# Mixer of a hybrid decoder step: 512-token segments, samples with the last segment, x split one segment ahead, outputs in the next unit

## The chip, the cores and the metric

The kernel runs on one core of one Trainium2 chip. The metric is device microseconds of one execution: the median of three runs before the change is 2094.01 us (2091.96 to 2094.44). TensorE is PE in the rows (its weight loads PEld), VectorE DVE, ScalarE ACT, GpSimd POOL and SyncE SP. An engine takes its instructions in order; where one waits for a semaphore, all behind it on that engine wait too.

## The reference, cut to what matters

One layer of a decoder for 2048 prompt tokens and 8 samples of 8 tokens, all fp32. The change is in the mixer:

```
u = x * (1.0 + scale1) + shift1
p = u @ w_in                      # 1024 x 3584
cb, cc, cv, q, f, i, g = split(p) # 7 parts of 512 columns
y_conv = cb * conv3(cc * cv)      # short causal convolution
f_gate = lb + (1 - lb) * sigmoid(f);  k = (1 - lb) * sigmoid(-f)
S_t = f_gate * S_(t-1) + k_t i_t^T;   o_t = q_t S_t    # 4 heads of 128
y_rec = o * rsqrt(mean(o^2) + eps) * gnorm_w * silu(g)
mix = concat(y_conv, y_rec) @ w_out
```

After it come the output projection with a LayerNorm, the routing, the experts and a last LayerNorm, which the change leaves as they are.

## The kernel before

`modulation_phase` multiplies the condition vectors with `w_mod`, which SP loads in ten chunks of 2 MB into a ring of four (`w_ring`), and makes masks. `mixer_phase` walks over 4 segments of 512 prompt tokens and 16 sample tokens, 528 columns, and in each over 4 heads: 16 **units**, written once inside two loops of the hardware.

A segment begins by turning its rows of x into columns. For each of 8 blocks k, PE transposes four 128x128 tiles and a strip of 16 sample rows into a half of PSUM that the projections use too (`pr[k % 2]`, L600, L601), ACT scales and shifts them (L481, L484, tile `u_f`), and DVE makes the two parts of a split into reduced-precision words (`u_hi` L771, `u_lo` L773). The projections need both parts of all 8 blocks.

A unit is seven projections of 1024 x 128 weights (L619): f, q, i, g, cb, cc, cv. Each is 8 blocks by 3 products (`w_hi u_hi`, `w_hi u_lo`, `w_lo u_hi`) by two halves of 264 columns, so 48 matmuls. A weight tile is loaded by SP (`load_tile`, ring of 4), split by ACT (`split_hi`, L458) and DVE (`split_lo`, L738). Between the projections PE does the recurrence of the same unit: transposes of v after project(2) (L640), scores by seven levels (`first_scores`, `mid_scores`, `last_scores`), `outputs` after project(5), and after project(6) transposes of the normalised output (L722). Some names: T is used below for the start of the first sigmoid of a unit (ACT L494), right behind project(0). DVE then computes the gates (L781 to L787), the query levels (L792 to L803), while POOL computes the key levels (L555, L556).

One PSUM bank, `pt`, holds in turn four things of a unit: the transposed v, the transposed k, the states' increments, and the transposed output. PE's next write waits on `pt_free`, which counts the readers: ACT or DVE after each of the first three, and DVE's `y_rec` product (L917) after the fourth. That product is the last of DVE's work in the unit. POOL stores y_conv, y_rec and the sample state (L563 to L573), and loads the rows of x of the next segment (`load_segment`).

The sample tokens ride along in every unit: small matmuls L676 to L680 and L694 to L697, and their own DVE and ACT instructions.

Of the kernel before, what the change touches and what calls it, by code (L numbers as in the profile page):

```python
# [67 lines left out]
WS = 4  # L68

# [16 lines left out]


def load_segment(eng, io, keep, seg):

    eng.dma_start(keep["x_rows"][:, :, :], io["x_prompt"][0, bass.ds(seg * SP_TOK, SP_TOK), :]  # L90
                  .rearrange("(t p) d -> p t d", p=P)).then_inc(keep["x_in"], 16)
    eng.dma_start(keep["xs_rows"][:, :], io["x_sample"].rearrange("b l d -> (b l) d")[bass.ds(seg * SS_TOK, SS_TOK), :]).then_inc(keep["x_in"], 16)


def modulation_phase(nc, io, keep, scr):
# [8 lines left out]
    with ExitStack() as ctx:  # L104
# [14 lines left out]
        blk_idx = sb("blk_idx", [P, NCH * CH // 2], I32)  # L119
# [3 lines left out]
        blk_f = sb("blk_f", [P, NCH * CH // 2])  # L123
# [15 lines left out]
        with nc.Block() as block:  # L139
            @block.sync  # L140
            def _(sp):
                sp.dma_start(c_rows[0:1, :], io["c_prompt"]).then_inc(c_in, 16)
                sp.dma_start(c_rows[1:NROW, :], io["c_sample"]).then_inc(c_in, 16)
                for c in range(NCHUNK):
                    if c >= WR:
                        sp.wait_ge(prod, c - WR + 1)
                    sp.dma_start(w_ring[:, c % WR], wv[:, :, c * 512:(c + 1) * 512]).then_inc(w_in[c % WR], 16)
                for j in range(2):
                    sp.dma_start(keep["w_raw"][:, j], io["w_in"][0].rearrange("(k p) n -> p k n", p=P)[:, :, UNIT_COLS[j]:UNIT_COLS[j] + P]).then_inc(keep["raw_in"][j], 16)
# [25 lines left out]
            def _(pool):  # L175
# [23 lines left out]
                                   base=0, pattern=[[-DEC_L, SB]], channel_multiplier=1)  # L199
# [6 lines left out]
                                   base=DEC_L - 1, pattern=[[DEC_L, SB]], channel_multiplier=-1).then_inc(idx_rdy, 1)  # L206


                for l in range(LEVELS):
                    h, nb = 1 << l, CH >> (l + 1)  # L210
                    if l:
                        pool.wait_ge(modT_ps, l + 1)
                    pool.iota(blk_idx[:, :].rearrange("p (c b h) -> p c b h", c=NCH, b=nb),
                              pattern=[[0, NCH], [2, nb], [0, h]], base=0, channel_multiplier=0).then_inc(idx_rdy, 1)
                pool.wait_ge(prod, WR)
                load_segment(pool, io, keep, 0)
# [111 lines left out]
def mixer_phase(nc, io, keep, scr, outs):  # L328
    ident, modT, head_par = keep["ident"], keep["modT"], keep["head_par"]
    lmask, ident_i, A, A_s = keep["lmask"], keep["ident_i"], keep["A"], keep["A_s"]  # L330
    x_rows, xs_rows, w_raw, x_in, raw_in = (keep[n] for n in ("x_rows", "xs_rows", "w_raw", "x_in", "raw_in"))
    state, conv_carry, conv_state_s, bmask = keep["state"], keep["conv_carry"], keep["conv_state_s"], keep["bmask"]
    with ExitStack() as ctx:
# [3 lines left out]
        seg_mod = sb("seg_mod", [P, 2 * KT, SB])  # L337
        u_f = sb("u_f", [P, 2, TS])
# [4 lines left out]
        par = sb("par", [P, 6])  # L343
        f_sig = sb("f_sig", [P, TS])
        k_sig = sb("k_sig", [P, TS])
        q_sig = sb("q_sig", [P, TS])
        g_sig = sb("g_sig", [P, TS])
        vT = sb("vT", [P, TS])
        cbs = sb("cbs", [P, TS])
        ccs = sb("ccs", [P, TS])  # L350
        q0 = sb("q0", [P, TS])
        ql = sb("ql", [P, LEVELS + 1, TS])
        kl = sb("kl", [P, LEVELS + 1, TS])
        wl0 = sb("wl0", [P, TS])
# [12 lines left out]
        o_sq = sb("o_sq", [P, NCH + 1, P])
        o_n = sb("o_n", [P, NCH + 1, P])
# [12 lines left out]
        tick = keep["tick"]  # L381
        s0_in = sem("s0_in")
# [4 lines left out]
        xT_ps, u_act, u_rdy = sem("xT_ps"), sem("u_act"), sem("u_rdy")  # L387
        ev = sem("act_evac")
        gates = sem("gates")
        q_lev, k_lev = sem("q_lev"), sem("k_lev")  # L390
        hg = sem("hg_ps")
        tok_rdy = sem("tok_rdy")
        a_rdy = sem("a_rdy")
        s_rdy = sem("s_rdy")
        smsk = sem("smsk")
        o_evac = sem("o_evac")
        o_mean, o_rs, o_nrm = sem("o_mean"), sem("o_rs"), sem("o_nrm")
        yc_rdy, yr_rdy, s1_rdy = sem("yc_rdy"), sem("yr_rdy"), sem("s1_rdy")
        stored, os_evac = sem("stored"), sem("os_evac")
# [3 lines left out]
        HG = 13  # L403
        (VT_, DIAG, L01, KT_, L23, L45, L6, SA, DS, DSS, O_, OT, OST) = range(1, HG + 1)
        lag = [j - 3 if j >= WS else (j - 2 if j < NT - WS else -3) for j in range(NT)]
        RC = 4

        def raw_count(j, u):

            s = j % WS  # L410
            uses = len([t for t in range(NT) if t % WS == s])
            return 16 * uses * u + 16 * (j // WS + 1)


        wl_n = [TS >> l if l <= SLEVELS else SP_TOK >> l for l in range(LEVELS + 1)]
        wl_at = [0, 0]
        for l in range(2, LEVELS + 1):
            wl_at.append(wl_at[-1] + wl_n[l - 1])
        assert wl_at[-1] + wl_n[-1] <= TS

        def decay(l, n):

            return wl0[:, 0:n] if l == 0 else wl[:, wl_at[l]:wl_at[l] + n]
# [1629 lines left out]
```

## Time and profile before

| stage | from to, us | what |
|---|---|---|
| modulation | 0 to 76 | `w_mod` streams in |
| mixer | 76 to 1062 | four segments, each a start and four units |
| output projection, routing | 1062 to 1420 | |
| experts, last norm | 1420 to 2093 | |
| span | 2092.9 | |
| profiled execution's own time | 2094.56 | |

PE is busy 1842.9 us of the span (88%), DVE 56%, ACT 29%, POOL 30%. In the mixer PE is the engine that has almost no gaps within a unit; its gaps stand at the segment starts. Durations of matmuls overlap, since they are pipelined, so a matmul's cost is read from start to start.

### The profile page before, as it was taken

The page shows a single profiled execution, that of the slowest core. Times are in us where ns is not written, and L with a number is a line of the kernel's source. Part 1 is how long each engine was busy: PE and PEld are TensorE (multiplying, and loading weights), DVE is VectorE, ACT ScalarE, POOL GpSimd, SP SyncE. Part 2 cuts the span into 40 slices and gives each one's busy share as a digit, 9 for nine tenths or more (in the row PEclk, how much of TensorE's full clock was granted, in tenths as well). Part 3 has the DMA queues.
Part 4 walks back from the last instruction along what each step waited for, and adds up shares of the span by engine and source line. Part 5 has one row for each costly group of instructions (what it writes and reads, how often), then busy time and mean ns, then how long its engine had stood idle before and what let it go on. Part 6 is the DMA issues. An engine that isn't in the chain of part 4 may idle for free. (4 is left out here: it accounts for less than half of the span.)

```text
span 2092.9 us, 35878 instructions
## 1 busy us (share of the span) xinstructions
PE 1842.9 (88%) x11244; PEld 1505.6 (72%) x11245; DVE 1167.8 (56%) x1928; ACT 616.2 (29%) x832; POOL 618.6 (30%) x773
## 2 busy tenths in 40 slices
PE   5699998999899998999968999346999999999685
PEld 1399997999889997999957888214666666666431
DVE  3366666666656664666647766522455433355188
ACT  0322223222222223222221111202456443455233
POOL 1022222211222220222215444272344322234245
PEclk8799998999989998999989999667999999999897
DMA  9622222222232222232165443544899956689495
GB/s 358 207 61 86 86 75 77 85 86 86 73 96 84 82 69 65 60 86 81 50 216 183 154 160 111 185 129 151 283 323 353 350 205 225 201 279 326 158 402 195
DMA packets 276929, 342.15 MB, mean 163 GB/s; under 512 B 18007, under 2 KB 225880, under 8 KB 274444
## 3 DMA queue, kind: packets, MB, share of 16 engines
q1 hardware_dynamic: 247196, 265.01, 39.1%
q0 software_dynamic: 24592, 75.28, 9.9%
q10 hardware_dynamic: 5106, 1.42, 0.4%
q8 instruction: 18, 0.29, 0.1%
q14 instruction: 17, 0.14, 0.0%
HBM read 277.12 MB, written 64.55 MB: 163 GB/s over the span
## 5 line engine op out<-in xcount | busy, mean ns | idle before, releaser
L619 PE MATMUL pr<-u_hi,w_hi 128*128 128x264 f32 x1792 | 377.3, 292 | 17.2 <-DVE u_lo L773 12.9
L619 PE MATMUL pr<-u_lo,w_hi 128*128 128x264 f32 x1792 | 367.9, 287 | 0.0
L619 PE MATMUL pr<-u_hi,w_lo 128*128 128x264 f32 x1792 | 367.7, 287 | 0.0
L619 PEld LDWEIGHTS pr<-u_hi,w_hi 128*128 128x128 f32 x1792 | 282.0, 191 | 18.8 <-issue 13.3
L619 PEld LDWEIGHTS pr<-u_lo,w_hi 128*128 128x128 f32 x1792 | 281.6, 191 | 0.0
L619 PEld LDWEIGHTS pr<-u_hi,w_lo 128*128 128x128 f32 x1792 | 280.6, 191 | 0.0
L1262 DVE TENSOR_TENSOR w_gu_lo<-w_gu_raw,w_gu_hi (+1 forms) x64 | 146.3, 2290 | 144.1 <-ACT w_gu_hi L1255 143.2
L738 DVE TENSOR_TENSOR w_lo<-w_raw,w_hi 128x1024 fp32r<-128x1024 f32 x114 | 139.5, 1236 | 94.8 <-ACT w_hi L458 91.3
L1793 PE MATMUL py<-w_dn_w,hhT 128*128 x400 | 184.8, 604 | 3.0 <-DMA w_dn_w<-in_w_e_down 2.3
L1770 PE MATMUL ph<-w_gu_hi,x_hi 128*128 (+1 forms) x408 | 176.7, 433 | 11.5 <-DVE x_lo L1727 10.8
L1770 PE MATMUL ph<-w_gu_hi,x_lo 128*128 (+1 forms) x408 | 160.7, 394 | 0.0
L1770 PE MATMUL ph<-w_gu_lo,x_hi 128*128 (+1 forms) x408 | 160.2, 393 | 0.0
L560 POOL TENSOR_TENSOR o_r<-o_ms,neg_half 128x5 f32<-128x5 f32 x16 | 19.2, 1197 | 474.8 <-DVE o_ms L887 474.8
L458 ACT ACTIVATE w_hi<-w_raw 128x1024 fp32r<-128x1024 f32 x114 | 119.9, 1053 | 67.2 <-PE pr L619 57.2
L1793 PEld LDWEIGHTS py<-w_dn_w,hhT 128*128 128x128 f32 x400 | 71.9, 189 | 84.9 <-issue 84.9
L1255 ACT ACTIVATE w_gu_hi<-w_gu_raw (+1 forms) x64 | 121.9, 1907 | 24.9 <-issue 13.4
L555 POOL TENSOR_TENSOR kl<-kl,wl 128x256 f32<-128x256 f32 (+1 forms) x112 | 83.4, 745 | 144.8 <-DVEq L783 57.2
L1770 PEld LDWEIGHTS ph<-w_gu_hi,x_hi 128*128 128x128 f32 x408 | 77.5, 190 | 46.7 <-issue 32.1
L632 PE MATMUL pa<-ql,kl 128*128 128x64 f32 (+1 forms) x992 | 109.8, 262 | 0.0
L632 PEld LDWEIGHTS pa<-ql,kl 128*128 128x128 f32 (+1 forms) x992 | 107.5, 182 | 0.0
L1922 PE MATMUL ps_y<-y_t,ident 128*128 128x512 f32 (+1 forms) x136 | 73.2, 692 | 34.5 <-DVE zw L1931 18.4
L1125 PE MATMUL pm<-wo_hi,y_hi 128*128 128x512 f32 (+1 forms) x272 | 89.8, 412 | 13.8 <-DVE wo_lo L1184 13.6
(332 smaller groups left out, 3042.0 us busy)
## 6 DMA issues: line engine op xcount, KB each, us to landing
w_raw<-in_w_in SPq DMA_DIRECT2D x114, 512.0 KB, 4.0
w_gu_raw<-in_w_e_gate SPq DMA_DIRECT2D x32, 1024.0 KB
w_gu_raw<-in_w_e_up SPq DMA_DIRECT2D x32, 1024.0 KB
w_dn_w<-in_w_e_down SPq DMA_DIRECT2D x32, 1024.0 KB
w_ring<-in_w_mod SPq DMA_DIRECT2D x10, 2048.0 KB, 20.6
y_t<-y_scratch SPq DMA_DIRECT2D x16, 1024.0 KB, 7.6
x_rows<-in_x_prompt POOLq DMA_DIRECT2D x4, 2048.0 KB, 8.3
y_raw<-y_scratch SPq DMA_DIRECT2D x16, 512.0 KB, 5.0
```

The lines of the kernel that those rows point to most:

```text
L458: act.activation(w_hi[:, j % WS], w_raw[:, j % WS], ACT.Copy).then_inc(hi_done, 1)
L555: pool.tensor_tensor(dst[:, :, 0, :], src[:, :, 0, :], wr, ALU.mult)
L560: pool.tensor_tensor(o_r[:, :], o_ms[:, :], keep["neg_half"][:, 0:NCH + 1], ALU.pow).then_inc(o_rs, 1)
L619: last = pe.matmul(pr[j % 2][:, a * 512:a * 512 + HALF], w[:, s, k, :], x[:, k, a * HALF:(a + 1) * HALF], start=(k == 0 and n == 0), stop= ...
L632: last = pe.matmul(out[0:tok, col + c * tok // 2:col + (c + 1) * tok // 2], kl[:, l, t0:t0 + tok], right, start=True, stop=True)
L738: dve.tensor_tensor(w_lo[:, j % WS], w_raw[:, j % WS], w_hi[:, j % WS].bitcast(F32), ALU.subtract).then_inc(lo_done, 1)
L1125: last = pe.matmul(pm[t % 2][0:n, hf * 512:(hf + 1) * 512], a[:, s, k, 0:n], w[:, k, hf * 512:(hf + 1) * 512], start=(k == 0 and m == 0), ...
L1255: act.activation(w_slot(keep["gu_hi"], s, lo, hi), w_slot(keep["gu_raw"], r, lo, hi), ACT.Copy).then_inc(keep["gu_h"], 1)
L1262: dve.tensor_tensor(w_slot(keep["gu_lo"], s, lo, hi), w_slot(keep["gu_raw"], r, lo, hi), w_slot(keep["gu_hi"], s, lo, hi).bitcast(F32), AL ...
L1770: last = pe.matmul(ph[:, :], x[:, k, :], w_slot(w, s, k * GU, (k + 1) * GU), start=(k == 0 and m == 0), stop=(k == KT - 1 and m == 2))
L1793: last = pe.matmul(py[:, hf * 512:(hf + 1) * 512], hhT[:, k, :], w_slot(dn_w, s_down, at, at + 512), start=(k == 0), stop=(k == KD - 1))
L1922: last = pe.matmul(ps_y[t % 2][0:n, hf * 512:(hf + 1) * 512], keep["ident"][0:n, 0:n], y2[0:n, s, k, hf * 512:(hf + 1) * 512], start=(k == ...
```

## The change

- The mixer is written out unit by unit, without hardware loops.
- Prompt segments stay at 512 tokens, but the samples leave them: all 64 sample tokens ride with the last segment. Units 0 to 11 have 512 columns, in one matmul instead of two (24 matmuls in a projection); units 12 to 15 have 576, in two halves of 288.
- The split x has two buffers (`ua`, `ub`). The columns of the next segment are transposed two blocks a unit, inside project(1) and project(2), and split by ACT (`convert`, now the high part too) and DVE (`low_u`). x comes by columns in 256 KB loads (`x_cols`, ring of 3) on SP's queue; the first three are issued in the modulation phase, behind the `w_mod` chunks. The load of x's rows by POOL in that phase is gone.
- The raw weight ring has 3 places instead of 4. SP also stores y and the sample state, between its loads; POOL issues no DMA in the mixer.
- The outputs of a unit move into the next one: `outputs(u - 1)` inside project(u, 0), the output's transposes inside project(u, 2), mean square and scaling on DVE before and after the next unit's gates, and the y_rec product (`recurrent_out`) behind the next unit's query levels. v's transposes stand inside project(u, 3) instead of in front of it.

The core of the diff; lines of "..." mark what is left out:

```diff
...
-                pool.wait_ge(prod, WR)
-                load_segment(pool, io, keep, 0)
...
+                for k in range(XR):
+                    sp.dma_start(keep["x_cols"][:, k], io["x_prompt"][0].rearrange("(t p) d -> p t d", p=P)[:, 0:XT, k * P:(k + 1) * P]).then_inc(keep["x_in"][k], 16)
...
-        u_hi = sb("u_hi", [P, KT, TS], F32R)
-        u_lo = sb("u_lo", [P, KT, TS], F32R)
...
+        ub_hi = sb("ub_hi", [P, KT, TW], F32R)
+        ub_lo = sb("ub_lo", [P, KT, TW], F32R)
...
+            ua_hi = early.enter_context(nc.sbuf_tensor("ua_hi", [P, KT, SP_TOK], F32R))
+            ua_lo = early.enter_context(nc.sbuf_tensor("ua_lo", [P, KT, SP_TOK], F32R))
...
+                def load_w(n):
+                    u, j = n // NT, n % NT
+                    sp.wait_ge(lo_done, n - WRAW + 1)
+                    col = (u % HEADS) * P + UNIT_COLS[j]
+                    sp.dma_start(w_raw[:, n % WRAW], wv[:, :, col:col + P]).then_inc(raw_in[n % WRAW], 16)
+
+                def load_x(q):
+                    s, k = q // KT, q % KT
+                    sp.wait_ge(xT_ps, q - XR + 1)
+                    sp.dma_start(x_cols[:, q % XR], xv[:, s * XT:(s + 1) * XT, k * P:(k + 1) * P]).then_inc(x_in[q % XR], 16)
...
+                def store_rec(u):
+                    s, h = u // HEADS, u % HEADS
+                    if samples(u):
+                        sp.wait_ge(s1_rdy, u - FIRST_S + 1)
+                        sp.dma_start(outs[5][0, :, h, :, :].rearrange("b k v -> k b v"), s1[:, :, :]).then_inc(s1_out, 16)
+                    sp.wait_ge(yr_rdy, u + 1)
+                    sp.dma_start(scr["y"][HEADS + h, :, s * SP_TOK:(s + 1) * SP_TOK], y_rec[:, 0:SP_TOK]).then_inc(yr_out, 16)
+                    if samples(u):
+                        sp.dma_start(scr["y"][HEADS + h, :, SEQ:NTOK], y_rec[:, SP_TOK:TW]).then_inc(yr_out, 16)
...
+                def convert(q):
+                    s, k = q // KT, q % KT
+                    act.wait_ge(xT_ps, q + 1)
+                    if q >= 2:
+                        act.wait_ge(u_rdy, q - 1)
+                    act.activation(u_f[:, q % 2, :], pr[q % 2][:, 512:1024], ACT.Identity,
+                                   bias=modT[:, k, 0:1], scale=modT[:, KT + k, 0:1]).then_inc(xT_free[q % 2], 1)
...
+                    act.activation(u_hi[s % 2][:, k, 0:SP_TOK], u_f[:, q % 2, :], ACT.Copy).then_inc(u_act, 1)
...
-                        project(0)
-                        project(1)
-                        project(2)
-                        v_transposes()
-                        project(3)
-                        first_scores()
-                        project(4, mid_scores)
-                        last_scores()
-                        project(5)
-                        outputs()
-                        project(6)
...
+                    project(u, 0, (lambda: outputs(u - 1)) if u else None)
+                    project(u, 1, lambda: between_1(u))
+                    project(u, 2, lambda: between_2(u))
+                    if u == FIRST_S - 1:
+                        transpose_samples()
+                    project(u, 3, lambda: v_transposes(u))
+                    first_scores(u)
+                    project(u, 4, lambda: mid_scores(u))
+                    last_scores(u)
+                    project(u, 5)
+                    project(u, 6)
...
+                        for m, (w, x) in enumerate(((w_hi, hi), (w_hi, lo), (w_lo, hi))):
+                            for a in range(2 if samples(u) else 1):
+                                c = HW_ if samples(u) else SP_TOK
+                                last = pe.matmul(pr[n % 2][:, a * 512:a * 512 + c], w[:, n % WS, k, :],
+                                                 x[:, k, a * c:(a + 1) * c],
+                                                 start=(k == 0 and m == 0), stop=(k == KT - 1 and m == 2))
...
+                def v_transposes(u):
+                    pe.wait_ge(ev, 6 * u + 3)
+                    pe.wait_ge(pt_free, 4 * u)
+                    for c in range(NCH):
+                        last = pe.transpose(pt[:, c * P:(c + 1) * P], vT[:, c * P:(c + 1) * P], ident[:, :])
+                    last.then_inc(hg, 1)
...
+                def out_transposes(u):
+                    pe.wait_ge(o_nrm, u + 1)
+                    pe.wait_ge(pt_free, 4 * u + 3)
+                    for c in range(NCH):
+                        last = pe.transpose(pt[:, c * P:(c + 1) * P], o_sq[:, c, :], ident[:, :])
+                    last.then_inc(hg, 1)
...
+                def between_1(u):
+                    if u < FIRST_S:
+                        transpose_x(KT * (u // HEADS + 1) + 2 * (u % HEADS))
+
+                def between_2(u):
+                    if u:
+                        out_transposes(u - 1)
+                    if u < FIRST_S:
+                        transpose_x(KT * (u // HEADS + 1) + 2 * (u % HEADS) + 1)
...
-                        dve.wait_ge(hg, HG * u + OST)
-                        dve.tensor_tensor(y_rec[:, 0:SP_TOK], pt[:, :], gg[:, 0:SP_TOK], ALU.mult).then_inc(pt_free, 1)
-                        dve.tensor_tensor(y_rec[:, SP_TOK:TS], pa[1][:, 0:SS_TOK], gg[:, SP_TOK:TS], ALU.mult).then_inc(pa_free[1], 1)
-                        dve.drain().then_inc(yr_rdy, 1)
...
+                def recurrent_out(u):
+                    dve.wait_ge(hg, hg_at[u, "OT"])
+                    if u:
+                        dve.wait_ge(yr_out, 16 * (u + extra(u)))
+                    dve.tensor_tensor(y_rec[:, 0:SP_TOK], pt[:, :], gg[:, 0:SP_TOK], ALU.mult).then_inc(pt_free, 1)
...
+                    q = KT * (u // HEADS + 1) + 2 * (u % HEADS)
+                    if u < FIRST_S:
+                        low_u(q)
+                    split_lo(n + 4)
+                    if u:
+                        recurrent_out(u - 1)
+                    if u < FIRST_S:
+                        low_u(q + 1)
+                    split_lo(n + 5)
...
```

In the changed code the other readers of `pt` add to `pt_free` as before: ACT after v and k, DVE after the increments.

The order of DVE, at the end of a unit before (y_rec is the output product, cy and y_conv the convolution):

```order
L912 COPY conv_carry<-cvv 128x2
L913 COPY conv_state_s<-cvv 128x4
L914 TENSOR_TENSOR y_conv<-cy,cbs 128x528
L916 REGISTER_ALU
L917 TENSOR_TENSOR y_rec<-pt,gg 128x512 [waits hg_ps]
L918 TENSOR_TENSOR y_rec<-pa,gg 128x16
L774 REGISTER_ALU
L774 COMPARE_AND_BRANCH
```

and of the changed kernel, the end of the query levels `ql` of a unit and what follows (`ub_lo` the split of x, `w_lo` that of a weight, y_rec that of the unit before):

```order
L979 TENSOR_TENSOR ql<-ql,wl 128x8x32
L980 COPY ql<-ql 128x8x32
L979 TENSOR_TENSOR ql<-ql,wl 128x4x64
L980 COPY ql<-ql 128x4x64
L831 TENSOR_TENSOR ub_lo<-u_f,ub_hi 128x512 [waits u_act]
L826 TENSOR_TENSOR w_lo<-w_raw,w_hi 128x1024 [waits hi_done]
L891 TENSOR_TENSOR y_rec<-pt,gg 128x512 [waits yr_out,hg_ps]
L831 TENSOR_TENSOR ub_lo<-u_f,ub_hi 128x512 [waits u_act]
L826 TENSOR_TENSOR w_lo<-w_raw,w_hi 128x1024 [waits hi_done]
L1002 SCALAR_TENSOR_TENSOR gg<-pr,head_par,gg 128x512 [waits act_evac]
```

The y_rec product moved from the end of its own unit to a place behind the seven query levels, one part of x and one weight of the next unit.

The order of PE before, at v's transposes between project(2) and project(3) (`pt<-ident,vT`):

```order
L619 MATMUL pr<-u_hi,w_lo 128x264 x2
L637 ISA
L638 ISA [waits act_evac]
L640 MATMUL pt<-ident,vT 128x128 [waits pt_free]
L640 MATMUL pt<-ident,vT 128x128 x3
L611 REGISTER_ALU
L615 REGISTER_ALU [waits lo_done]
L619 MATMUL pr<-u_hi,w_hi 128x264 [waits pr_free1]
L619 MATMUL pr<-u_hi,w_hi 128x264
```

and of the changed kernel, first the middle of project(2), where the output of the unit before is transposed into `pt`, then the middle of project(3) of the same unit, where v is:

```order
L678 MATMUL pr<-ua_lo,w_hi 128x512
L678 MATMUL pr<-ua_hi,w_lo 128x512
L783 MATMUL pt<-ident,o_sq 128x128 [waits pt_free,o_nrm]
L783 MATMUL pt<-ident,o_sq 128x128 x3
L651 MATMUL pr<-ident,x_cols 128x128 [waits xT_free1,x_in2]
L651 MATMUL pr<-ident,x_cols 128x128 x3
L678 MATMUL pr<-ua_hi,w_hi 128x512
```

```order
L678 MATMUL pr<-ua_hi,w_hi 128x512
L678 MATMUL pr<-ua_lo,w_hi 128x512
L678 MATMUL pr<-ua_hi,w_lo 128x512
L703 MATMUL pt<-ident,vT 128x128 [waits pt_free,act_evac]
L703 MATMUL pt<-ident,vT 128x128 x3
L678 MATMUL pr<-ua_hi,w_hi 128x512
L678 MATMUL pr<-ua_lo,w_hi 128x512
```

The output's transposes and x's now stand inside project(2), and v's transposes, 24 projection matmuls later, wait for `pt_free` once more.

## Rows read from the trace of the kernel before

**Rows 1.** timeline of ACT (start, length in us): first sigmoid, units 2, 3
```profile
215.21 0.61 ACT L494 ACTIVATE f_sig<-pr 128x528 f32<-128x528 f32 x1 [6.09 <-PE pr L619]
...
271.29 0.61 ACT L494 ACTIVATE f_sig<-pr 128x528 f32<-128x528 f32 x1 [6.12 <-PE pr L619]
```

**Rows 2.** timeline of PE: a segment's end, the next one's start
```profile
320.06 0.60 PE L722 MATMUL pt<-ident,o_n 128*128 128x128 f32 x4
...
321.18 0.66 PE L600 MATMUL pr<-ident,x_rows 128*128 128x128 f32 x4 [0.36 <-DVEq L901]
...
326.79 1.12 PE L600 MATMUL pr<-ident,x_rows 128*128 128x128 f32 x4 [4.04 <-DVE u_hi L771]
...
339.25 0.80 PE L619 MATMUL pr<-u_hi,w_hi 128*128 128x264 f32 x2 [3.25 <-DVE u_lo L773]
```

**Rows 3.** windows there: busy by engine; third from the end, granted clock
```profile
326.00:339.00 13.00, 7.91 (x30) 5.36 (x30) 9.35 (x18) 8.70 (x19) 3.88 (x7) 0.50 0.20 61
...
342.00:343.00 1.00, 1.00 (x9) 1.00 (x8) 0.00 (x0) 0.00 (x0) 0.00 (x0) 0.76 1.04 426
```

**Rows 4.** timeline of PE: matmuls of 264 and of 512 columns in steady runs
```profile
222.23 0.41 PE L619 MATMUL pr<-u_hi,w_hi 128*128 128x264 f32 x2
...
225.89 0.40 PE L619 MATMUL pr<-u_hi,w_hi 128*128 128x264 f32 x2
...
1505.09 0.39 PE L1770 MATMUL ph<-w_gu_hi,x_lo 128*128 x1
...
1509.86 0.39 PE L1770 MATMUL ph<-w_gu_hi,x_lo 128*128 x1
```

**Rows 5.** timeline of PE: v's transposes, sample work and outputs of unit 2
```profile
227.56 0.65 PE L640 MATMUL pt<-ident,vT 128*128 128x128 f32 x4 [0.78 <-ACT vT L504]
...
247.32 0.21 PE L676 MATMUL pa<-q,kl 128*16 128x16 f32 x2
...
247.83 1.06 PE L685 MATMUL pt<-v_tok,k_tok 128*128 128x128 f32 x8
...
254.69 0.69 PE L694 MATMUL pa<-vs_msk,ks_tok 16*128 16x256 f32 x2
...
256.17 0.49 PE L703 MATMUL po<-v_tok,A 128*128 128x128 f32 x2
...
257.98 0.49 PE L619 MATMUL pr<-u_hi,w_hi 128*128 128x264 f32 x2
```

**Rows 6.** timeline of PE: two chunks of the modulation phase
```profile
55.39 2.07 PE L238 MATMUL ps_m<-w_ring,cT 128*32 128x512 f32 x16
...
60.50 1.92 PE L238 MATMUL ps_m<-w_ring,cT 128*32 128x512 f32 x16 [2.18 <-DMA w_ring<-in_w_mod]
```

**Rows 7.** timeline of ACT: the mixer's first work, and unit 0's first sigmoid
```profile
77.22 2.00 ACT L458 ACTIVATE w_hi<-w_raw 128x1024 fp32r<-128x1024 f32 x2 [4.64 <-PEq L593]
...
102.94 0.61 ACT L494 ACTIVATE f_sig<-pr 128x528 f32<-128x528 f32 x1 [9.45 <-PE pr L619]
```

**Rows 8.** lines: groups on ACT and DVE, busy us, mean ns, idle before
```profile
L481 ACT ACTIVATE u_f<-pr,modT 128x512 f32<-128x512 f32 x32 | 24.9, 777 | 34.7 <-PE pr L601 33.5 <-issue 1.1
...
L738 DVE TENSOR_TENSOR w_lo<-w_raw,w_hi 128x1024 fp32r<-128x1024 f32 x114 | 139.5, 1236 | 94.8 <-ACT w_hi L458 91.3 <-issue 3.0
...
L773 DVE TENSOR_TENSOR u_lo<-u_f,u_hi 128x528 fp32r<-128x528 f32 x32 | 22.7, 709 | 3.0
...
L917 DVE TENSOR_TENSOR y_rec<-pt,gg 128x512 f32<-128x512 f32 x16 | 10.9, 683 | 0.0
```

**Rows 9.** timeline of DVE: the last query level of unit 0
```profile
119.10 0.29 DVE L803 COPY ql<-ql 128x256 f32<-128x256 f32 x1
```

**Rows 10.** timeline of PE: the mixer's last output transposes and its last work
```profile
1054.06 0.60 PE L722 MATMUL pt<-ident,o_n 128*128 128x128 f32 x4
...
1059.91 0.37 PE L729 MATMUL pa<-ident,conv_carry 128*2 128x128 f32 x1 [5.09 <-DVEq L920]
```

**Rows 11.** window of the output phase, which is written out
```profile
1120.00:1330.00 210.00, 202.38 (x1076) 168.97 (x1074) 132.72 (x133) 30.22 (x44) 103.19 (x47) 0.97 0.42 138
```

More of the change, by code:

```diff
@@ L416, in mixer_phase, with samples, width, extra @@
[L416 to L423, printed above, removed]
+        xv = io["x_prompt"][0].rearrange("(t p) d -> p t d", p=P)
+        def samples(u):
+            return u >= FIRST_S
+        def width(u):
+            return TW if samples(u) else SP_TOK
+        def extra(u):
+            return max(0, u - FIRST_S)
@@ new lines, in mixer_phase @@
+        STEPS = ("O", "OT", "VT", "DIAG", "L01", "KT", "L23", "L45", "L6", "DS")
+        STEPS_S = ("OS", "DS1", "O", "DS0", "OT", "OST", "VT", "DIAG", "L01", "KT", "L23", "L45", "L6", "DS", "SA")
+        hg_at, pa_at = {}, ({}, {})
+        count, uses = 0, [0, 0]
+        for u in range(UNITS + 1):
+            for step in (STEPS_S if u >= FIRST_S else STEPS):
+                late = step in ("OS", "DS1", "O", "DS0", "OT", "OST")
+                owner = u - 1 if late else u
+                if owner < 0 or owner >= UNITS or (step in ("OS", "DS1", "DS0", "OST") and not samples(owner)):
+                    continue
+                count += 1
+                hg_at[owner, step] = count
+                for b, on in enumerate((("OS", "DS0", "DIAG", "L23", "L6"), ("DS1", "OST", "L01", "L45", "SA"))):
+                    if step in on:
+                        pa_at[b][owner, step] = uses[b]
+                        uses[b] += 1
@@ L536, in _ @@
+                outputs_out(UNITS - 1)
             @block.gpsimd
             def _(pool):
[L538 to L578 removed]
@@ L580, in _, with root @@
-                with pool.Fori(0, SEGS - 1) as seg:
-                    pool.wait_ge(xT_ps, KT * seg + KT)
-                    load_segment(pool, io, keep, seg + 1)
-                    segment(seg)
-                segment(SEGS - 1)
+                def root(u):
+                    c = NCH + 1 if samples(u) else NCH
+                    pool.wait_ge(o_mean, u + 1)
+                    pool.tensor_tensor(o_r[:, 0:c], o_ms[:, 0:c], keep["neg_half"][:, 0:c], ALU.pow).then_inc(o_rs, 1)
+                for u in range(UNITS):
+                    if u:
+                        root(u - 1)
+                    for l in range(LEVELS):
+                        n = width(u) if l < SLEVELS else SP_TOK
+                        hh = 1 << l
+                        pool.wait_ge(gates, 8 * u + (l + 1))
+                        src, dst = blocks(kl[:, l, 0:n], hh), blocks(kl[:, l + 1, 0:n], hh)
+                        wsrc = decay(u, l, n // hh)
+                        wr = wsrc.rearrange("p (b two) -> p b two", two=2)[:, :, 1:2].broadcast_to([P, n // (2 * hh), hh])
+                        pool.tensor_tensor(dst[:, :, 0, :], src[:, :, 0, :], wr, ALU.mult)
+                        pool.tensor_copy(dst[:, :, 1, :], src[:, :, 1, :])
+                        pool.drain().then_inc(k_lev, 1)
@@ new lines, in pa_wait, with level @@
+                def pa_wait(u, step):
+                    for b in range(2):
+                        if (u, step) in pa_at[b]:
+                            pe.wait_ge(pa_free[b], pa_at[b][u, step])
+                def level(l, out, col, tok=P, nch=NCH, base=0):
+                    hh = 1 << l
+                    for c in range(nch):
+                        t0 = base + c * tok
+                        right = blocks(ql[:, l, t0:t0 + tok], hh)[:, :, 1, :]
+                        last = pe.matmul(out[0:tok, col + c * tok // 2:col + (c + 1) * tok // 2],
+                                         kl[:, l, t0:t0 + tok], right, start=True, stop=True)
+                    return last
@@ L727, in _ @@
+                outputs(UNITS - 1)
+                out_transposes(UNITS - 1)
                 pe.wait_ge(fin, 1)
```

953 lines of the change are left out of this document (496 added, 457 removed).

## The prediction

> **What bounds the kernel now.** I read the busy shares by stage first, then PE's timeline in the mixer, then the waits before its gaps, and last DVE's timeline, because the change makes PE wait for DVE at a new place. In the mixer PE is the bound: within a unit its matmuls follow each other, and the pitch from one first sigmoid to the next, 215.21 to 271.29, is 56.1 us [rows 1]. T below is the time of that sigmoid. What is lost lies at the segment starts: from 321.18, the first transposes of x, to 339.25, the first projection, pass 18.1 us, with a wait of 4.04 us for the DVE split in it [rows 2]. Behind that wait the granted clock stands at 0.50, the lower of TensorE's two levels, 1.2 GHz; it is still 0.50 when the projections begin and rises at about 342.75 [rows 3], so 3.5 us of dense matmuls ran at half speed and lost 1.7. A boundary costs 19.8 us, and there are three of them behind the first start.
>
> **What the change does to PE's work.** A pair of 264-column matmuls takes (225.89 - 222.23) / 15 = 0.244 us, a projection 24 x 0.244 = 5.86. Of 512-column matmuls with as many weight loads, in the experts, 21 steps take 4.77 us, 0.227 each [rows 4]; a projection then takes 24 x 0.227 = 5.45, 0.41 less. The columns' part is unchanged; the fixed part is paid half as often. The Trainium skill (TensorE: Matmul & The Clock Gate, "Wait — 56ns, not 53.3ns?") gives a warm matmul N / 2.4 GHz plus about 2.5 ns; by it a projection would save 0.2 us only, and units 0 to 11 would give back some 17 us of the sum. The rows show a fixed part of 12 to 14 ns, so they decide.
>
> The sample work leaves units 0 to 11: 0.51 us of scores (247.32 to 247.83) and 1.48 of outputs (254.69 to 256.17) [rows 5]. The output's transposes between projections, 320.06 to 321.18, took 1.12 [rows 2] and now stand inside project(2); four transposes there cost 0.6.
>
> **The start.** The rows of x, 2 MB, no longer come between the `w_mod` chunks, which are 2 MB too and follow each other in 5.1 us (55.39 to 60.50) [rows 6]. The chunks end earlier by that; x's first three column loads now queue behind them, 0.75 MB, beside weights that were already there. I take 5.1 us (bounds 0 and 6). ACT then begins at 77.2 - 5.1 = 72.1: 2.0 us for two weights [rows 7], then 8 blocks of two instructions of at most 0.78 (the known one, L481, and a copy of equal size), 12.4 us; behind it DVE's low part 0.71 [rows 8], three matmuls at half clock 1.4, and 0.3 to the sigmoid: T of unit 0 is 88.9, where it was 102.94 [rows 7]. Project(0) runs block by block with this, which hides it. x's ring of three delays this by 5 us if each of the five late loads holds ACT a microsecond. The lower clock costs some 1.7 us more behind it.
>
> **Unit 0** has no outputs of a unit before: 56.1 - 7 x 0.41 - 0.51 - 1.48 - 1.12 - 0.78 (the wait for v's copy [rows 5], now covered by half a projection) + 2 x 0.6 (x) = 50.5.
>
> **The new wait, units 1 to 15.** v's transposes need `pt` free four times per finished unit, so they wait for the y_rec product of the unit before. That product now stands on DVE behind gates, scaling, query levels, a part of x and a weight. Unit 0 of the trace shows this DVE chain with POOL starting at once, as it will when it stores nothing: from T at 102.94 to the last level's end, 119.10 + 0.29, are 16.4 us [rows 7, 9]. To it come the scaling, 0.75 (a product of 512 elements is 0.68, L917, and a drain), low part 0.7, weight 1.24, y_rec 0.68 [rows 8], less 0.2 for narrower tiles: the bank is free at T + 19.6. PE arrives at T - 0.3 + 2.5 x 5.45 + 3 x 0.6 = T + 15.1. It stalls 4.5 us, in the middle of project(3), and everything on PE is queued behind: the rest of project(3), the scores, and with them DVE's placing, so nothing makes it good within the unit.
>
> From the release to the next T: before, from v's transposes at 227.56 to 271.29 are 43.7 us [rows 1, 5]; less five projections (29.3), sample work (2.0) and output transposes (1.1), plus four and a half new ones (24.5), is 35.8. The pitch at full clock is 19.6 + 35.8 = 55.4. A stall of 4.5 us is longer than the 4.04 behind which the clock stood at 0.50 [rows 2, 3]; I take 4 us of half speed behind each, which lose 2.0 (bounds: nothing, and 3.5, twice the boundary's loss). The Trainium skill (same page, "HAM oscillation — how this bites in real kernels") says that a kernel which waits between bursts starts each burst at the lower clock; the boundary agrees, and the sum holds it. So 57.4 us a unit, 1.3 more than before: what the wide matmuls and the moved samples save, the wait takes. Eleven units: 631.4, and 0.9 for the wider project(0) of unit 12.
>
> **Units 12 to 15** have halves of 288 columns; between 0.122 and 0.227 us that is 0.132, a projection 6.34, 0.89 more than 5.45. The remainder grows by 4.5 x 0.89 = 4.0, the scores of all samples by 0.75, and their outputs by between two and four times 1.48 (four times the samples, some of it fixed); I take 4.4. The wait ends at T + 19.9. Sum 19.9 + 35.8 + 4.0 + 0.75 + 4.4 + 2.0 = 66.9, three times to the last T, 200.7. From that to the end of the last projection are 66.9 less the next project(0) with outputs, 12.9: 54.0.
>
> **The end.** From the output transposes to the last PE work were 5.9 us, 1054.06 to 1059.91 [rows 10], the convolution on DVE. Now the last unit's outputs come behind its last projection: state update, mean square, root, scaling, transposes, y_rec. I take 8 more, 13.9 (bounds 3.3, what outputs take on PE, 254.69 to 257.98 [rows 5], and four times that).
>
> **Sum.** 88.9 + 1.7 + 50.5 + 632.3 + 200.7 + 54.0 + 13.9 = 1042.0, where 1059.9 stood: 17.9 less. Of the gain, 59 comes from the boundaries, 14 from the start, 6 from unit 0; units 1 to 11 give back 14, the sample units about 43 (part of it work that left the others), the rest goes at the end. The stages behind are untouched. The profiled execution took 2094.56, so 2076.7; its median is 0.55 lower: **2076**.
>
> Costed at nothing: POOL's root and key levels (started earlier, done before T + 15), raw weights in three places (a load waits on a split done at least 9 us before its own is due), SP's stores between loads. If a store held the weight loads back so far that a projection waited for a split, its price would be that split's 1.24 us a unit [rows 8], 20 in all.
>
> **Rivals.** (1) The clock stays low longer: the same stalls, but half clock for 10 us behind each. From 326 to 339 it stayed at 0.50 through 13 us [rows 3]; against it, PE was busy only 7.9 of these, and here the work is dense. Loss 5.0 instead of 2.0, 15 x 3.0 = 45: 2121. It is slower than before once a stall loses 3.2 us, over 6.4 us at half clock. Chance 0.14. (2) The clock does not fall in most units, or DVE is 2 us sooner: 15 x 2.0 = 30 less: 2046. For it: the stall is barely longer than the one seen. Chance 0.18. (3) The outputs are hidden as meant: no stall, 15 x 6.5 = 97 less: 1979. It needs DVE at y_rec 4.5 us sooner than its own rows allow. Chance 0.04. (4) DVE's chain is 1.5 us later, since scaling and splits now run beside POOL: 22 more, 2099, no change that can be told or a little slower. Chance 0.10. (5) Written-out code starves PE: the output phase is written out as well, and PE is busy 202.4 of 210 us in it [rows 11], so this has no price here.
>
> **Numbers.** The forecast has 0.54, its own range 2058 to 2095. The range that should hold 8 of 10 reaches to the second rival and past the fourth: 2042 to 2104. About 0.2%, 4 us, is what a measurement can tell from no change. Faster: 0.53 of the forecast, 0.18, 0.04, so 0.75; same 0.09, mostly the fourth; slower 0.16, the first and a part of the fourth.
>
> **What would show it.** In the trace after, PE's longest wait in the mixer must be v's transposes for DVE's y_rec, 15 times near 4.5 us, with clock 0.5 behind; first sigmoids at about 89, then a pitch of 50 once, 57 eleven times, 67 three times; no gap at units 4, 8, 12; the mixer's last PE work near 1042. I am wrong if that wait is missing or under 2 us, if the pitch is at the 50 to 53 us of PE's work alone, or if another wait (a weight, x's split) is longer.

## The result, and the profile after

The changed kernel takes 2070.1 us (median of 4 runs, 2068.0 to 2080.1); the kernel before took 2093.0 in the same comparison. The ratio is 0.990, 95% interval 0.988 to 0.993. The forecast was 2076, faster.

The profiled execution is the 2080.1 of the four. Its mixer gave back more than the total shows. The 1059.91 of [rows 10], from which the forecast counts, is the start of the first of eight small matmuls that close the mixer. In the kernel after, that one starts 23.8 us earlier, where 17.9 were forecast:

```profile
1036.10 0.37 PE L817 MATMUL pa<-ident,conv_carry 128*2 128x128 f32 x1 [0.76 <-DVEq L1059]
```

The output projection starts 24 us earlier. By the experts' first matmul only 13 are left. The lines of PE in these two stages (count, durations in ns, first and last start), each first of the kernel before, then after:

```profile
L1125 PE MATMUL pm<-wo_hi,y_hi x272: 387/395/775, 1075.4 to 1312.8; 128*128 128x512 f32 x128, 128*64 128x512 f32 x8
L1264 PE MATMUL pm<-wo_hi,y_hi x272: 387/395/775, 1051.3 to 1291.4; 128*128 128x512 f32 x128, 128*64 128x512 f32 x8
```

```profile
L1770 PE MATMUL ph<-w_gu_hi,x_hi x408: 387/389/796, 1430.6 to 1963.0; 128*128 x133, 128*128 128x512 f32 x3
L1909 PE MATMUL ph<-w_gu_hi,x_hi x408: 387/389/797, 1417.6 to 1947.5; 128*128 x133, 128*128 128x512 f32 x3
```

From 1291.4 to 1417.6 are 126 us; the change does not touch this code, and the kernel before needs 118 there (1312.8 to 1430.6), the ten experiments 115 to 121. The other three runs (2068.0, 2068.1 and 2072.2) have no trace.

The waits of PE in the mixer, 95 to 1040 us, of the kernel after; columns are what waited, for whom, the sum, how often, the longest:

```profile
PE pt L703 <- DVE y_rec L891: 52.8, 15, 4.4
PE pt L783 <- DVEq L869: 4.6, 1, 4.6
PE pa L817 <- DVEq L1059: 0.8, 1, 0.8
```

The first row is the forecast one: v's transposes (L703) wait for DVE's y_rec product (L891), once in each unit but the first. No wait for x or for a weight is left, so the boundaries are gone. The timeline of PE around that wait in unit 1, from the transposes that feed the product (L783), and DVE's up to the product:

```profile
152.54 0.60 PE L783 MATMUL pt<-ident,o_sq 128*128 128x128 f32 x4
...
158.79 0.40 PE L678 MATMUL pr<-ua_hi,w_lo 128*128 128x512 f32 x1
162.90 0.63 PE L703 MATMUL pt<-ident,vT 128*128 128x128 f32 x4 [3.71 <-DVE y_rec L891]
```

```profile
150.16 0.69 DVE L867 TENSOR_TENSOR o_sq<-o_tok,o_r 128x512 f32<-128x512 f32 x1
...
159.92 0.29 DVE L980 COPY ql<-ql 128x256 f32<-128x256 f32 x1
160.32 0.69 DVE L831 TENSOR_TENSOR ub_lo<-u_f,ub_hi 128x512 fp32r<-128x512 f32 x1
160.93 1.22 DVE L826 TENSOR_TENSOR w_lo<-w_raw,w_hi 128x1024 fp32r<-128x1024 f32 x1
162.07 0.68 DVE L891 TENSOR_TENSOR y_rec<-pt,gg 128x512 f32<-128x512 f32 x1
```

The product's input is there at 153.1; DVE, which waits for nothing in between, reaches it at 162.07. Windows of the same stretch (length, busy time of the engines, then the granted clock): in the wait the clock is still 1.00, behind it the clock is at 0.50 for 3.4 us, although PE is busy throughout. How long it stays low differs from unit to unit, as shown further down.

```profile
160.00:162.00 2.00, 0.00 (x0) 0.00 (x0) 1.88 (x4) 0.00 (x0) 0.00 (x0) 1.00 0.00 0
162.00:164.00 2.00, 1.10 (x7) 1.04 (x8) 1.86 (x4) 0.44 (x1) 0.00 (x0) 0.98 0.23 64
164.00:168.00 4.00, 4.00 (x13) 3.14 (x13) 0.71 (x1) 0.24 (x2) 0.00 (x0) 0.58 0.91 271
168.00:172.00 4.00, 4.00 (x33) 3.77 (x33) 2.77 (x5) 2.06 (x3) 0.00 (x0) 1.00 0.08 24
```

The first sigmoids, ACT's timeline (units 0, 1, 2, 12 and 15), answer to [rows 1] and [rows 7]:

```profile
93.15 0.60 ACT L571 ACTIVATE wl<-pr 128x512 f32<-128x512 f32 x1 [4.34 <-PE pr L678]
...
143.91 0.60 ACT L571 ACTIVATE wl<-pr 128x512 f32<-128x512 f32 x1 [1.72 <-PE pr L678]
...
200.53 0.60 ACT L571 ACTIVATE wl<-pr 128x512 f32<-128x512 f32 x1 [1.72 <-PE pr L678]
...
774.36 0.65 ACT L571 ACTIVATE wl<-pr 128x576 f32<-128x576 f32 x1 [2.08 <-PE pr L678]
...
971.52 0.65 ACT L571 ACTIVATE wl<-pr 128x576 f32<-128x576 f32 x1 [3.34 <-PE pr L678]
```

| step | forecast | measured |
|---|---|---|
| ACT's first work in the mixer | 72.1 | 72.14 |
| T of unit 0 | 88.9, and 1.7 behind it | 93.15 |
| unit 0 | 50.5 | 50.76 |
| T to the release of the bank | 19.6 | 18.84 (143.91 to 162.07 + 0.68) |
| the wait | 4.5 | 3.71 (mean 52.8 / 15 = 3.5) |
| pitch, units 1 to 11 | 57.4 | 57.3 ((774.36 - 143.91) / 11) |
| pitch, sample units | 66.9 | 65.7 ((971.52 - 774.36) / 3) |
| last T to the last projection's end | 54.0 | 51.4 |
| from there to PE's last work (the first of the closing eight) | 13.9 | 13.2 |
| the mixer's last PE work (the same one) | 1042.0 | 1036.1 |

### The profile page after: what moved, and what is told of

The parts are those of the page before. It is cut to its first block and busy times, and to the rows that moved or that the text cites. A ratio compares the mean times of both kernels' runs of the same rounds, so it can differ in the third digit from the quotient of the medians.

```text
span 2078.2 us, 28737 instructions
## 1 busy us (share of the span) xinstructions
PE 1817.4 (87%) x9032; PEld 1401.5 (67%) x9033; DVE 1119.6 (54%) x1715; ACT 612.9 (29%) x746; POOL 571.7 (28%) x685
## 5 line engine op out<-in xcount | busy, mean ns | idle before, releaser
L626 POOL TENSOR_TENSOR o_r<-o_ms,neg_half 128x4 f32<-128x4 f32 (+1 forms) x16 | 16.8, 1050 | 720.5 <-DVEq L862 720.5
L678 PE MATMUL pr<-ub_hi,w_hi 128*128 128x288 f32 (+1 forms) x672 | 193.0, 341 | 0.0
L678 PE MATMUL pr<-ua_hi,w_hi 128*128 128x512 f32 x448 | 188.3, 420 | 0.0
L678 PE MATMUL pr<-ub_hi,w_lo 128*128 128x288 f32 (+1 forms) x672 | 187.6, 333 | 0.0
L678 PE MATMUL pr<-ub_lo,w_hi 128*128 128x288 f32 (+1 forms) x672 | 187.3, 333 | 0.0
L678 PE MATMUL pr<-ua_lo,w_hi 128*128 128x512 f32 x448 | 182.2, 407 | 0.0
L678 PE MATMUL pr<-ua_hi,w_lo 128*128 128x512 f32 x448 | 182.0, 406 | 0.0
L678 PEld LDWEIGHTS pr<-ub_hi,w_hi 128*128 128x128 f32 x672 | 116.3, 193 | 11.9 <-issue 2.3
L678 PEld LDWEIGHTS pr<-ub_hi,w_lo 128*128 128x128 f32 x672 | 116.1, 192 | 10.9
L678 PEld LDWEIGHTS pr<-ub_lo,w_hi 128*128 128x128 f32 x672 | 116.6, 192 | 9.5
```

Of the source, the lines that this page charges most:

```text
L678: last = pe.matmul(pr[n % 2][:, a * 512:a * 512 + c], w[:, n % WS, k, :], x[:, k, a * c:(a + 1) * c], start=(k == 0 and m == 0), stop=(k = ...
```

## The experiments

Theory: the wait costs its own length and the half clock behind it, 15 times, and nothing makes it good. Rivals: it covers another wait that would come next; the clock falls for another reason; later slack makes it good. Ratios are to the kernel before, run on the same chip; the changed kernel stands at 0.990, and 0.001 is 2.1 us.

**The product earlier.** On DVE:

```
  dve.tensor_tensor(ql[:, 0, 0:w], q0[:, 0:w], wl0[:, 0:w], ALU.mult)
  dve.drain().then_inc(q_lev, 1)
+ if u:
+     recurrent_out(u - 1)
  for l in range(LEVELS):
  ...
  split_lo(n + 4)
- if u:
-     recurrent_out(u - 1)
```

> The y_rec product of the unit before moves on DVE from behind the query levels, a low part of x and a weight split to right behind the first query level, about 11 us after the first sigmoid instead of 18. Theory (the wait of v's transposes costs its own 3.7 us and 2.2 us of half clock behind it, 15 times): the wait is gone, the clock stays at 1.0 through units 1 to 15, the pitch falls from 57.3 to 51.4 us, and the time from 2070 to about 1982. Rival (the wait hides another one, of a score for DVE or POOL, that comes next): the pitch stays above 55 and the time above 2035. Rival (only the clock costs, the unit is bound by DVE's chain): about 2038.

Measured: 1987.8 us, ratio 0.951 (0.950 to 0.953). The pitch, ACT's timeline, is 51.17:

```profile
141.82 0.60 ACT L571 ACTIVATE wl<-pr 128x512 f32<-128x512 f32 x1 [1.72 <-PE pr L678]
...
192.99 0.60 ACT L571 ACTIVATE wl<-pr 128x512 f32<-128x512 f32 x1 [1.72 <-PE pr L678]
```

The window 144 to 930 of this kernel: PE busy in all of it, clock 1.00. Of the kernel after, the same window: 735.80 busy, clock 0.96.

```profile
144.00:930.00 786.00, 786.00 (x4778) 693.18 (x4777) 506.63 (x956) 227.93 (x320) 158.86 (x224) 1.00 0.30 88
```

```profile
144.00:930.00 786.00, 735.80 (x4158) 637.02 (x4157) 464.25 (x857) 211.89 (x294) 148.88 (x210) 0.96 0.28 82
```

So the wait covered no other, and by this edit the wait and its clock cost 82 us of the changed kernel ((0.990 - 0.951) x 2093). The theory's 88 was near; both rivals fall. The trace of the changed kernel adds up to the same by another way: 52.8 us of waits, and 56.9 us at a clock of 0.50 behind 13 of the 15 (windows of half a microsecond behind each wait), which lose half of that, 28.4; together 81.2.

**v's transposes later.** On PE: `project(u, 3, lambda: v_transposes(u))` becomes `project(u, 3)` and `v_transposes(u)` behind it.

> v's transposes move from the middle of project(3) to its end; DVE is unchanged. PE arrives there 2.7 us later, at about the first sigmoid + 17.8, and the bank is free at + 18.8. Theory: the wait shrinks to about 1.0 us, the 2.7 us of matmuls that stood behind it now lie beside DVE's chain, and a wait this short leaves the clock at 1.0: 15 x (2.7 + 2.2) = 74 less, about 1997. If the clock falls behind a short wait as well: about 2029. Rival (the end of the unit is set by DVE or ACT, which get v later): no gain, 2070.

Measured: 2002.5 us, ratio 0.959 (0.956 to 0.961); pitch 52.3 in most units, and in the waits of PE:

```profile
PE pt L703 <- DVE y_rec L892: 10.7, 12, 1.6
```

What stood behind the wait now lies beside DVE's chain. In the window 144 to 930 the clock is 1.00: waits of at most 1.6 us did not lower it. The theory's number holds within 6 us.

**The wait filled.** Ahead of the wait, in units 1 to 15:

```
+ if u:
+     pe.wait_ge(po_free, u)
+     for i in range(16):
+         pe.matmul(po[:, :], w_hi[:, (NT * u + 3) % WS, i % 4, :],
+                   (u_hi[u // HEADS % 2])[:, i % 4, 0:512], start=True, stop=True)
  pe.wait_ge(pt_free, 4 * u)
```

> Sixteen matmuls of 512 columns into a bank that is free there are added ahead of v's transposes in units 1 to 15; their products are overwritten unread. They take 16 x 0.227 = 3.6 us, as long as the wait. Theory (PE idle in the wait is what lowers the clock): y_rec comes when it came, PE is busy until then, the granted clock stays at 1.0, and the 13 stretches at 0.50 behind the waits, 64.8 us in all, which lose 32, are gone: about 2038. Rival (the clock falls for another reason, the scores' small matmuls for instance): the stretches stay, 2070 or a little more.

Measured: in the profiled run 2042.3 us; over all four a median of 2050.2, ratio 0.982 (0.980 to 0.985). In its trace PE waits for y_rec once, 0.6 us, the clock is 1.00 from 144 to 930, and the pitch is 55.02:

```profile
252.15 0.60 ACT L571 ACTIVATE wl<-pr 128x512 f32<-128x512 f32 x1 [1.72 <-PE pr L678]
...
307.17 0.60 ACT L571 ACTIVATE wl<-pr 128x512 f32<-128x512 f32 x1 [1.72 <-PE pr L678]
```

So PE's idle time is what lowers the clock here. The changed kernel's pitch of 57.3 splits, in the mean of units 1 to 11: 51.3 of PE's work (the first experiment), 3.7 of wait, 2.3 of half clock (4.6 us of it). The filled kernel's mean is 55.2, since the sixteen matmuls take 3.9 us where the wait took 3.7. The unprofiled runs were 5 to 14 us longer than that trace. I ran the kernel once more for this.

> The kernel that fills the wait with sixteen matmuls, once more, to see where its unprofiled runs (2047 to 2056) may differ from its profile (2042). If the clock: stretches at 0.50 are back in some units. If the stages behind the mixer: first sigmoids at the same times, pitch 55.02, and a longer way from the output projection to the experts than 115.4 us.

Measured, in one run: 2045.2, clock 1.00 in the mixer again, pitch 55.02, 117 us to the experts: a run like the first profiled one. Why the four runs gained only some 17 us over the changed kernel by the ratios, where the two traces show 26 and 24 by the start of the output projection, stays open.

**The product later.** The y_rec product moves behind `low_u(q + 1)` and `split_lo(n + 5)`.

> The y_rec product moves behind one more weight split and, in units 1 to 11, one more low part of x: 1.8 us later in 11 units, 1.2 in 4, 25 us of wait in all. Theory (every microsecond of this wait is a microsecond of the unit): waits near 5.5 us, at least 25 us more, 2095, and up to 2115 if the clock also stays low for 6.8 us behind each. Rival (a longer wait is made good by later waits in the unit): no more than 2080.

Measured: 2094.1 us, ratio 1.003 (1.000 to 1.005), 25 more than the changed kernel. The waits of PE:

```profile
PE pt L703 <- DVE y_rec L891: 76.4, 15, 6.1
```

The waits grew by 23.6 us and the time by about 25: a microsecond of this wait is a microsecond of the kernel. The time at 0.50 behind the waits hardly grew, 60.8 us in all where it was 56.9. With this one product 1.6 us later ((76.4 - 52.8) / 15) the whole change is worth nothing.

**x back at the boundary.** On the kernel with the early product; PE's part, with the conversions, splits and loads moved in the same way:

```
  for u in range(UNITS):
+     if u and u % HEADS == 0:
+         for q in range(2 * u, 2 * u + KT):
+             transpose_x(q)
+     if u == FIRST_S:
+         transpose_samples()
      project(u, 0, ...)
```

> On the kernel with the early y_rec product: x's transposes and conversions of segments 1 to 3 move back from the units to the segment starts, as a block of eight ahead of the first projection, with the samples' ahead of unit 12. Theory (the boundaries were worth their 19.8 us): eight blocks at ACT's 1.4 us and the first projection at half clock behind them, some 15 us three times, less 2 x 0.44 us of transposes in 12 units, 10.6: about 34 more, 2022, with a gap at units 4, 8 and 12 and the clock at 0.50 in it. Rival (eight blocks cost PE no more in one place than in twelve units, since the next unit's first projection overlaps them): under 10 more, below 1998.

Measured: 2023.8 us, ratio 0.967, 34 more than without. The pitch in a unit falls to 50.3, and the units that hold a boundary take 62.9, 61.9 and 70.3. Windows at the first one:

```profile
290.00:293.00 3.00, 1.26 (x7) 1.06 (x8) 1.87 (x4) 1.46 (x4) 0.00 (x0) 0.66 0.63 184
293.00:301.00 8.00, 7.12 (x24) 5.24 (x23) 4.33 (x7) 7.39 (x11) 0.00 (x0) 0.50 0.54 152
```

ACT is busy for 7.39 of 8 us, one block of x every 1.4 us, and PE follows at half clock. Two boundaries cost 12 us above the pitch each; the third, with the samples' conversion, takes 17 more than that unit took without.

**The start.** On the kernel with the early product:

```
  for k in range(KT):
+     if n == 0 and k + 2 < KT:
+         transpose_x(k + 2)
  ...
- for q in range(KT):
+ for q in range(2):
      transpose_x(q)
```

and x's loads ahead of the third weight's on SP.

> On the kernel with the early y_rec product, two edits at the start: the first projection's eight steps alternate with the last six of x's eight block transposes, where it stood behind all of them; and x's five late loads are issued ahead of the samples' rows and the third weight. Theory (the step of the prediction that failed: the first projection is not hidden beside x's conversion, 7 us behind the last transposes; and PE waits 3.3 us for the fourth block of x): the first sigmoid comes at about 87 where it came at 91.06 to 93.15, the rest unchanged: 1984. Rival (the third weight comes late instead, or the half clock takes the gain): no change, 1988.

Measured: 1986.1 us, ratio 0.950 (0.948 to 0.953), no difference in time that can be told from 0.951. The first sigmoid stands at 89.99; nine traces without the edit have it between 90.5 and 94.5. So the start became earlier by 0.5 to 4.5 us, and not as early as the 87 expected.

**Halves of 256 columns.** On the kernel with the early product, in units 0 to 11:

```
- for a in range(2 if samples(u) else 1):
-     c = HW_ if samples(u) else SP_TOK
+ for a in range(2):
+     c = HW_ if samples(u) else SP_TOK // 2
  ...
```

The second half is written 256 columns behind the first, in the same 512 columns of `pr`.

> On the kernel with the early y_rec product, where PE waits for nothing in a unit and the pitch stands at 51.17 us: the projections of units 0 to 11 run again as two halves, of 256 columns, so that the fixed part of a matmul is paid twice. The prediction's term (264 columns take 0.122 us, 512 take 0.227, so 0.41 us a projection): 7 x 0.41 = 2.9 us a unit, pitch about 54.0, 12 x 2.9 = 34 us in all, 2022. Rival (the pace in the trace after, 13 matmuls of 512 columns in 3.03 us, 0.233 each, against a pair of 256 at 0.244 less 16 columns, 0.237): 0.1 us a projection, pitch about 51.9, 8 us in all, 1996.

Measured: 1977.7 us, ratio 0.946 (0.944 to 0.948), pitch 50.27: faster, where both expectations had it slower. The pace of PE, first of this kernel (22 pairs from the one row to the other), then of the kernel after (17 matmuls):

```profile
141.69 0.39 PE L679 MATMUL pr<-ua_lo,w_hi 128*128 128x256 f32 x2
...
146.68 0.39 PE L679 MATMUL pr<-ua_hi,w_lo 128*128 128x256 f32 x2
```

```profile
125.82 0.39 PE L678 MATMUL pr<-ua_hi,w_hi 128*128 128x512 f32 x1
...
129.78 0.39 PE L678 MATMUL pr<-ua_hi,w_lo 128*128 128x512 f32 x1
```

A pair of 256 takes 4.99 / 22 = 0.227 us, one of 512 takes 3.96 / 17 = 0.233. The same edit on the changed kernel alone:

> The changed kernel with the projections of units 0 to 11 in halves of 256 columns, nothing else. By the pace seen with the early product (a pair of 256 columns 0.227 us, one of 512 columns 0.233): a projection 0.16 us shorter; the 2.5 ahead of the wait only lengthen it, from 3.7 to about 4.0 us, the 4.5 behind it shorten the unit by 0.7: 12 units, some 8 us, 2061. By the prediction's term (a narrow projection 0.41 longer): 4.5 x 0.41 x 11 and 2.9 for unit 0, 23 more, 2093.

Measured: 2071.8 us, ratio 0.991 (0.988 to 0.993), not to be told from the changed kernel's 0.990, where some 8 us less were expected. Its waits:

```profile
PE pt L705 <- DVE y_rec L893: 56.3, 15, 4.7
```

The pitch falls by 0.6 only, to 56.7: of the 0.9 us that PE saves in a unit, the part ahead of the wait goes into a longer wait. The four runs spread over 15 us, so the remaining 7 cannot be seen in the times.

**All of it.** The early product, halves of 256, and the start's edits.

> The early y_rec product, projections of units 0 to 11 in halves of 256 columns, and the two edits at the start, together. If the gains add: pitch 50.27 in 11 units, first sigmoid near 90, 2 to 3 us below the kernel with the first two alone (1977.7), about 1975, 0.945 of the kernel before. If the start's gain is lost again in the first unit: 1977.7.

Measured: 1974.9 us (median of 5), ratio 0.944 (0.942 to 0.946), the fastest kernel of this study: pitch 50.27 in units 1 to 10, first sigmoid at 88.92. Against the kernel with the early product and the halves alone (0.946) the difference is within the intervals.

## Why the prediction was right

The mechanism was the one forecast, and its sizes nearly so. "The new wait": v's transposes wait for y_rec 15 times, 3.5 us in the mean where 4.5 were worked out; in unit 1 the release came 0.8 us earlier than summed. "From the release to the next T": 19.6 + 35.8 made 55.4 at full clock; in the trace after, the means of units 1 to 11 are 19.1 to the end of the wait and 35.9 behind it, less what the half clock lost. "I take 4 us of half speed behind each, which lose 2.0": in these units it was 4.6 us, which lose 2.3. That the pitch came out within 0.1 us is in part luck: the 35.8 holds four and a half projections that each took 0.15 more than summed, 0.7 together, and what made up for it was not traced.

Rival 1 (10 us of half clock) fell: behind the 13 waits that lowered the clock it was back at 1.00 after 2.7 to 6.1 us, and 6.4 was worked out as the point at which the kernel would be slower than before. The longest and the shortest stand behind waits of the same 3.7 us, in unit 4 (wait until 335.32) and in unit 8 (until 563.97):

```profile
336.00:341.00 5.00, 5.00 (x14) 3.95 (x14) 1.14 (x2) 0.60 (x1) 0.00 (x0) 0.50 0.85 245
342.00:344.00 2.00, 2.00 (x21) 2.00 (x21) 1.39 (x2) 1.11 (x2) 0.00 (x0) 1.00 0.00 0
```

```profile
564.00:566.00 2.00, 2.00 (x7) 1.80 (x8) 1.79 (x2) 0.60 (x1) 0.00 (x0) 0.50 0.57 155
567.00:570.00 3.00, 3.00 (x23) 2.69 (x21) 0.68 (x2) 1.31 (x2) 0.00 (x0) 1.00 0.72 211
```

Rival 2 (no fall of the clock in most units) holds only for the last two units, whose waits are the shortest. PE's timeline, and a window of the first of them with the clock at 1.00:

```profile
926.41 0.63 PE L703 MATMUL pt<-ident,vT 128*128 128x128 f32 x4 [2.65 <-DVE y_rec L891]
...
990.81 0.63 PE L703 MATMUL pt<-ident,vT 128*128 128x128 f32 x4 [2.62 <-DVE y_rec L891]
```

```profile
912.00:932.00 20.00, 17.35 (x134) 16.90 (x133) 14.87 (x30) 5.51 (x7) 7.77 (x12) 1.00 0.34 98
```

Their shortness alone does not settle it. In the changed kernel with halves of 256 a wait of 2.63 us, in unit 15, was followed by 2.7 us at 0.50:

```profile
982.41 1.09 PE L705 MATMUL pt<-ident,vT 128*128 128x128 f32 x4 [2.63 <-DVE y_rec L893]
```

```profile
982.50:985.00 2.50, 2.50 (x12) 2.50 (x13) 1.23 (x1) 0.60 (x1) 0.00 (x0) 0.50 0.45 140
```

Rival 3 would have needed the product at its new place in the first experiment; rival 4's later chain did not come. No code starved PE: 786 of 786 us busy with the early product. One sign was missed: the longest single wait of PE in the mixer is not that for y_rec (4.4 us) but one of 4.6, once, where the last unit's output waits for DVE at the mixer's end (L783 above). It lies within the term for the end.

The result is 6 us under the forecast, and so is the mixer's end in the trace. Errors of both signs cancelled in part: the end of unit 0 came 2.8 us later than summed, and all that follows took 8.7 less. The traced execution as a whole, 2080.1, is 3 above the 2076.7 that was summed for it, because it lost some 8 us behind the mixer, where the forecast has nothing. These steps failed:

"Project(0) runs block by block with this, which hides it": PE's code has all eight block transposes ahead of the first projection, which therefore came behind them, partly at half clock. The trace of after shows it, with the wait for x's ring of three ahead of it:

```profile
79.36 3.16 PE L651 MATMUL pr<-ident,x_cols 128*128 128x128 f32 x12 [3.31 <-DMA x_cols<-in_x_prompt]
83.23 1.12 PE L651 MATMUL pr<-ident,x_cols 128*128 128x128 f32 x4 [0.71 <-DMA x_cols<-in_x_prompt]
85.22 1.11 PE L651 MATMUL pr<-ident,x_cols 128*128 128x128 f32 x4 [0.88 <-DMA x_cols<-in_x_prompt]
85.99 0.77 PE L678 MATMUL pr<-ua_hi,w_hi 128*128 128x512 f32 x1
```

From 85.99 to T are 7.2 us. With T at 93.15 the first unit's end came 2.8 later than summed. The size is this run's: the nine traces with this start have T between 90.5 and 94.5, and 88.9 + 1.7 is 90.6.

"A projection then takes 24 x 0.227 = 5.45, 0.41 less": it takes 24 x 0.233 = 5.60, so 0.26 less; the pace from the experts [rows 4] did not carry over. And the reason given is wrong. The columns' part is not unchanged: 16 of 528 columns left with the samples, by an estimate from the clock of 2.4 GHz 0.16 us of a projection. A fixed part paid half as often did not help either: a pair of 256 columns is faster than one matmul of 512. So the projections gained by losing the samples' columns, and the wide matmul gave back 0.15 us of it against two halves of 256. What 264 columns cost above 256 (0.122 to 0.113 us each) is more than their 8 columns, 3.3 ns at 2.4 GHz. The Trainium skill (TensorE: Matmul & The Clock Gate, "Wait — 56ns, not 53.3ns?") gives N / 2.4 GHz plus some 2.5 ns; the rows have 6.7 ns above N / 2.4 GHz at 256 columns, 12 at 264 and 288, 20 at 512. By its figure 512 columns would cost less than the pair; the measurement decides.

A sample unit was summed 1.2 us too long and the way from the last T to the last projection's end 2.6, which more than made up for the first two. Most of both is half clock that was not lost: the sum has 2.0 us in every unit, and units 12 to 15 lost 1.7, 1.5, 0 and 0.

One term is right as a sum but says less than it seems to. "59 comes from the boundaries": before, the pitch with a boundary in it was 75.6 to 76.8 us instead of 56.1, and now it is 57.7 to 58.7 where the mean is 57.3. But this is not all due to x's new place. With x back in blocks of eight under the new code, the boundaries cost 12.6 + 11.6 + 17.4 = 42 us, and the units give 10 of it back, which leaves 32 in the trace; by the times of that experiment moving x alone is worth 34. Why the old boundaries cost some 18 more than these was not tried. The half clock behind them was read a little long: 0.76 from 342 to 343 [rows 3] means that it rose at 342.5, 3.2 us after the projections began and not 3.5.

## What to carry to other kernels

When work is moved into the next unit to hide it, write down for each of its steps when its last input is ready and where its result is waited for, engine by engine: here the product's input was ready 9 us before DVE reached it, and its place in DVE's order was worth 82 us, more than three times the whole change. A wait in the middle of PE's stream costs its length and, behind 13 of the 15 here, some microseconds at half clock, so moving independent matmuls to the front of the wait pays as well. Take a matmul's pace from its own shape and place in the kernel; a pace from another stage had the wrong size here, and the explanation for it the wrong sign.

## What the hardware showed unexpectedly

The pace of a matmul is not smooth in its columns. In these mixers one of 256 takes 0.113 us, 264 takes 0.122 [rows 4], 288 takes 0.132 and 512 takes 0.233, with a weight load each; in the experts 512 takes 0.227 [rows 4]. The 288 are from PE's timeline in the kernel with the early product (18 pairs in 4.76 us):

```profile
771.95 0.42 PE L678 MATMUL pr<-ub_hi,w_lo 128*128 128x288 f32 x2
...
776.71 0.43 PE L678 MATMUL pr<-ub_hi,w_lo 128*128 128x288 f32 x2
```

In the code the halves of 256 lie side by side in 512 columns of `pr`, those of 264 and 288 start 512 columns apart. Whether that is the cause was not tried.

The half clock behind a wait has no fixed length. In the kernel after, waits of 3.7 us were followed by 2.7 to 6.1 us at 0.50 with PE busy. In most units the clock fell while PE still waited; in four (units 1, 6, 9 and 12) it fell only about 1 us after PE had begun again, as in the windows of unit 1 above.
